# Weights as the stationary fp32 operand in an encoder step on eight cores

## The diff under test

All weights become the stationary operand, in fp32 and straight from where the transfer put them: tiles of 128x128, past which 72 (or 76) columns of activations go. The results have features on partitions, which is the form that the next matrix takes, so the conversions, splits and transposes go. Only v is still made with tokens on partitions, from two blocks with xn as the stationary operand. The ring has 15 slots of 1 MB; a slab comes in two transfers of 512 KB, and the w_down units (11 tiles, half of an output block's rows) come in one each, the last in three. A slot is free when TensorE has used it. The sums over features of the three RMS norms are now products with a matrix of ones, and the norm's factor is applied to x ahead of the matrices. w_down comes after all gate and up blocks, one output block of 128 features at a time.

```diff
+WHOLE = (0, SLAB // 2, SLAB)
+HALVES = (0, SLAB // 2, SLAB)
+def edges(n):
+    if n < FIRST_DOWN:
+        return HALVES if n < 2 else WHOLE
+    if n == UNITS - 1:
+        return (0, 5 * P, 8 * P, HALF_F)
+    return (0, HALF_F)
...
+RAW = 15
...
+            for n in range(UNITS):
+                slot, at = n % RAW, edges(n)
+                if n == 0:
+                    for i in range(2):
+                        sp.dma_start(xt[:, four(i), :].rearrange("p k n -> p (k n)"), x_t[i]).then_inc(xt_loaded[i], 16)
+                if n >= RAW:
+                    for i in range(pieces(n - RAW)):
+                        sp.wait_ge(loaded[slot][i], 16 * loads_to(n - RAW, i))
+                    sp.wait_ge(unit_used, n - RAW + 1)
+                src = slabs[n] if n < FIRST_DOWN else downs[n - FIRST_DOWN]
+                for i in range(pieces(n)):
+                    cut = slice(at[i], at[i + 1])
+                    sp.dma_start(w[:, slot, cut], src[:, cut]).then_inc(loaded[slot][i], 16)
...
-                        pe.matmul(out, hi[:, k], w_hi[:, n % RING, c], start=k == first_k, stop=False)
-                        pe.matmul(out, lo[:, k], w_hi[:, n % RING, c], start=False, stop=False)
-                    pe.wait_ge(lo_ready, pieces_to(n - 1) + piece + 1)
-                    for k, c in columns:
-                        done = pe.matmul(out, hi[:, k], w_lo[:, n % RING, c], start=False, stop=k == last_k)
...
+            def piece_there(n, column):
+                if column in edges(n)[:-1]:
+                    i = edges(n).index(column)
+                    pe.wait_ge(loaded[n % RAW][i], 16 * loads_to(n, i))
...
+            def tiles(name, moving):
...
+                rows, out = rows_of(name), psum(name)
+                for j in range(tiles_of(name)):
+                    n, first = FIRST_UNIT[name] + j // 2, j % 2 * KD * P
+                    for k in range(KD):
+                        at = first + k * P
+                        piece_there(n, at)
+                        if name in ("C0", "gate0") and j == 0 and k % KS == 0:
+                            pe.wait_ge(x_ready if name == "C0" else x2_ready, k // KS + 1)
+                        last = pe.matmul(out[:, j, :], w[:, n % RAW, at:at + P], moving[:, k, 0:rows],
+                                         start=k == 0, stop=k == KD - 1)
+                    if j % 2:
+                        last.then_inc(unit_used, 1)
+            def v_block(name):
+                bank_there(name)
+                for k in range(KD):
+                    n, at = FIRST_UNIT[name] + k // KS, k % KS * W
+                    piece_there(n, at)
+                    last = pe.matmul(z[:, bank(name), :], xn[:, k, :], w[:, n % RAW, at:at + W],
+                                     start=k == 0, stop=k == KD - 1)
+                    if k % KS == KS - 1:
+                        last.then_inc(unit_used, 1)
...
+                    out = mix[:, g // KS, g % KS * OWN:(g % KS + 1) * OWN]
+                    last = pe.matmul(out, v[:, g * P:(g + 1) * P], ws[:, g, :], start=True, stop=True)
...
+            def sum_squares(out, src, ks, first, final):
+                for k in ks:
+                    last = pe.matmul(out, ones[:], src[:, k, :], start=k == first, stop=k == final)
+                return last
+            def down(name):
+                bank_there(name)
+                out = z[:, bank(name), 0:OWN]
+                for k in range(KF):
+                    n, at = FIRST_UNIT[name] + k // (KF // 2), k % (KF // 2) * P
+                    piece_there(n, at)
+                    last = pe.matmul(out, w[:, n % RAW, at:at + P], hid[:, k, :], start=k == 0, stop=k == KF - 1)
+                    if k % (KF // 2) == KF // 2 - 1:
+                        last.then_inc(unit_used, 1)
...
+            for name in ("C0", "h0", "C1", "h1"):
+                tiles(name, xn)
+            for name in ("v0", "v1"):
+                v_block(name)
+            for name in ("u0", "u1", "B0", "B1"):
+                tiles(name, xn)
+            mixing()
+            for name in ("gA0", "gA1", "gB0", "gB1"):
+                tiles(name, xn)
+            pe.wait_ge(a_made, 2)
+            tiles("pa0", a)
+            pe.wait_ge(bconv_made, 2)
+            tiles("pb0", bconv)
+            tiles("pa1", a)
+            tiles("pb1", bconv)
+            pe.wait_ge(m_made, 2)
+            tiles("wo0", m)
+            tiles("wo1", m)
+            squares = sq[:].rearrange("p k n -> p (k n)")[:, 0:KD * OWN].rearrange("p (k n) -> p k n", k=KD)
+            for n in range(2):
+                pe.wait_ge(sq2_made, n + 1)
+                last = sum_squares(sum_2, squares, range(n * KS, (n + 1) * KS), 0, KD - 1)
+            last.then_inc(stat_done, 1)
+            for b in range(len(FF_TILES)):
+                tiles(f"gate{b}", x2n)
+                tiles(f"up{b}", x2n)
+            pe.wait_ge(h_made, len(FF_TILES))
+            for n in range(KD):
+                down(f"down{n}")
+                if n:
+                    pe.wait_ge(sq3_made, n)
+                    sum_squares(sum_3, squares, range(n - 1, n), 0, KD - 1)
+            pe.wait_ge(sq3_made, KD)
+            sum_squares(sum_3, squares, range(KD - 1, KD), 0, KD - 1).then_inc(stat_done, 1)
...
+            def inverse_root(n, src, rows):
...
+                dve.reciprocal(r, root[:, 0:rows])
+                link(dve.tensor_scalar(ms[:, 0:rows], src, 1.0 / D, EPS, ALU.mult, ALU.add))
+                link(dve.tensor_tensor(t, r, r, ALU.mult))
+                link(dve.tensor_tensor(t, t, ms[:, 0:rows], ALU.mult))
+                link(dve.scalar_tensor_tensor(fac[:, 0:rows], t, 3.0, r, ALU.subtract, ALU.mult))
...
+            inverse_root(2, sum_2, OWN)
+            for n in range(2):
+                dve.tensor_tensor(x2n[:, four(n), :], x2n[:, four(n), :], spread_tokens(KS, OWN), ALU.mult).then_inc(x2_ready, 1)
...
-                act.copy(w_hi[:, s % RING, at], w_raw[:, s % RAW, at]).then_inc(hi_ready, 1)
...
-                dve.tensor_tensor(w_lo[:, s % RING, at], w_raw[:, s % RAW, at], fbits(w_hi[:, s % RING, at]),
-                                  ALU.subtract).then_inc(lo_ready, 1)
```

More of the change, by code:

```diff
@@ L29 @@
 KD = D // P
-W = 512
-KS = 4
-SLAB = KS * W
+KF = D_FF // P
 GROUPS = 8
 TAPS = 3
[L38 to L73, removed]
@@ L76 @@
[L76 to L91, removed]
@@ L92 @@
[L92 to L105, removed]
@@ L143 @@
-NORM_MIX, NORM_FFN, CONV_W, STATE = 0, KD, 2 * KD, 2 * KD + TAPS * KD
+SLAB = 2048
+KS = 4
+W = 512
+HALF_F = KF // 2 * P
+IN_AT = {name: n * D for n, name in enumerate(("u", "v", "B", "C", "h", "gA", "gB"))}
+BLOCKS = ["C0", "h0", "C1", "h1", "v0", "v1", "u0", "u1", "B0", "B1", "gA0", "gA1", "gB0", "gB1",
+          "pa0", "pb0", "pa1", "pb1", "wo0", "wo1"]
+FF_TILES = [4, 4, 4, 4, 4, 2]
+FF_LAST = len(FF_TILES) - 1
+for _b in range(len(FF_TILES)):
+    BLOCKS += [f"gate{_b}", f"up{_b}"]
+BLOCKS += [f"down{_n}" for _n in range(KD)]
@@ new lines, with kind_of, number_of, tiles_of @@
+MATRIX = {"pa": "w_pa", "pb": "w_pb", "wo": "w_o", "gate": "w_gate", "up": "w_up"}
+def kind_of(name):
+    return name.rstrip("0123456789")
+def number_of(name):
+    return int(name[len(kind_of(name)):])
+def tiles_of(name):
+    return FF_TILES[number_of(name)] if kind_of(name) in ("gate", "up") else 4
+def units_of(name):
+    return 2 if kind_of(name) in ("v", "down") else tiles_of(name) // 2
+FIRST_UNIT, UNITS = {}, 0
+for _name in BLOCKS:
+    FIRST_UNIT[_name] = UNITS
+    UNITS += units_of(_name)
@@ new lines, with block_end, loads_to @@
+FIRST_DOWN = FIRST_UNIT["down0"]
+def block_end(name):
+    return FIRST_UNIT[name] + units_of(name)
+WHOLE = (0, SLAB // 2, SLAB)
[6 more added lines that the diff above has]
+    return (0, HALF_F)
+def pieces(n):
+    return len(edges(n)) - 1
+RAW = 15
+MAX_PIECES = 3
+def loads_to(n, i):
+    return sum(pieces(m) > i for m in range(n % RAW, n + 1, RAW))
+Z_BANKS = 5
@@ L166, in trunk_kernel @@
         lnb = sb("lnb", [P, D])
[L167 to L170, removed]
+        col = sb("col", [P, COLS])
+        gain = sb("gain", [P, NORMS])
+        ws = sb("ws", [P, GROUPS, OWN])
+        bs = sb("bs", [P, GROUPS, OWN])
+        u = sb("u", [P, KD, OWN])
+        c_sb = sb("c_sb", [P, KD, CONV])
         xc = sb("xc", [P, KD, CONV])
+        halo = sb("halo", [P, KD, 2 * HALO])
+        left = sb("left", [P, KD, 2 * HALO])
@@ L183, in trunk_kernel @@
-        ident = sb("ident", [P, P])
+        gates = sb("gates", [P, 2, KD, OWN])
+        a = sb("a", [P, KD, OWN])
+        m = sb("m", [P, KD, OWN])
+        m_b = sb("m_b", [P, KS, OWN])
+        x2 = sb("x2", [P, KD, OWN])
+        x2n = sb("x2n", [P, KD, OWN])
+        silu = sb("silu", [P, 2, KS, OWN])
+        hid = sb("hid", [P, KF, OWN])
+        y = sb("y", [P, KD, OWN])
+        ones = sb("ones", [P, P])
+        ms = sb("ms", [P, P])
+        root = sb("root", [P, P])
+        inv = sb("inv", [P, P])
@@ L210, in trunk_kernel @@
```

(275 more changed lines are left out.)

513 lines of the change are left out of this document (70 added, 443 removed).

## What the kernel has to compute

```python
def spatial_gate(v, w_s, b_s):
    ...
    ws = jnp.where(mask[None], w_s, jnp.zeros_like(w_s))
    out = jnp.einsum('gij,bcjgd->bcigd', ws, vr) + b_s.T[None, None, :, :, None]
    return out.reshape(bsz, n_chunks * GMLP_CHUNK, WIDTH_A)[:, :L]

def mixer(xn, conv_prev, w_in, ln_g, ln_b, w_s, b_s, conv_w, w_pa, w_pb, w_o):
    z = xn @ w_in
    u_a, v_a, bg, cg, hh, ga, gb = jnp.split(z, SPLIT_IDX, axis=-1)
    u = jax.nn.gelu(u_a, approximate=False)
    v = layernorm(jax.nn.gelu(v_a, approximate=False), ln_g, ln_b)
    a = u * spatial_gate(v, w_s, b_s)
    L = xn.shape[1]
    xc = jnp.concatenate([conv_prev, cg * hh], axis=1)
    conv = conv_w[0] * xc[:, :L] + conv_w[1] * xc[:, 1:L + 1] + conv_w[2] * xc[:, 2:]
    bconv = bg * conv
    m = jax.nn.sigmoid(ga) * (a @ w_pa) + jax.nn.sigmoid(gb) * (bconv @ w_pb)
    return m @ w_o, xc[:, -(CONV_WIDTH - 1):], v

def swiglu(x, w_gate, w_up, w_down):
    return (jax.nn.silu(x @ w_gate) * (x @ w_up)) @ w_down

def trunk(x, conv_states, ...):
    ...
        mo, c_new, v_rows = mixer(rmsnorm(x, norm_mix[l]), conv_states[l], ...)
        x = x + mo
        x = x + swiglu(rmsnorm(x, norm_ffn[l]), w_gate[l], w_up[l], w_down[l])
    ...
    return rmsnorm(x, norm_final), jnp.stack(new_conv), jnp.stack(new_v)
```

## The kernel as it stood

| What | Value |
|---|---|
| Time, median of 3 runs | 259.38 us (257.71 to 260.18) |
| Profiled execution: span of the slowest core | 254.0 us |
| Spans of the eight cores | 249.4 to 254.0 us |
| PE busy | 224.9 us (89%) |
| PEld busy | 132.8 us (52%) |
| DVE busy | 215.6 us (85%) |
| ACT busy | 183.1 us (72%) |
| DMA moved, mean | 77.96 MB, 307 GB/s |
| Chain that ended last | DMA 44%, DVE 22%, PE 18%, ACT 10% |

### Profiler output for the unedited kernel

One profiled execution on the slowest core, in us unless ns is written; L12 is line 12 of the kernel. 1 busy time (PEld: TensorE's weight loads), 2 busy tenths in 40 slices (PEclk: granted clock), 3 DMA queues, 4 the chain that ended last, 5 costly groups with the idle time before them and its releaser, 6 DMA issues.

```text
span 254.0 us, 3043 instructions; the slowest of 8 cores (249.4 to 254.0 us)
## 1 busy us (share of the span) xinstructions
PE 224.9 (89%) x986; PEld 132.8 (52%) x986; DVE 215.6 (85%) x252; ACT 183.1 (72%) x226; POOL 34.4 (14%) x29
## 2 busy tenths in 40 slices
PE   1599999857999996899999989999999999999990
PEld 1376554424766642546664645566664545547750
DVE  0688958899999798889999999999877879888894
ACT  1779768855858691699665798887685676686793
POOL 5105000081340398000000000000000000000001
PEclk9999999999999999999999999999999999999998
DMA  6999999999999999999999999999999999999801
GB/s 140 305 315 344 325 324 350 314 294 344 321 341 299 343 326 299 324 341 339 335 341 332 296 317 335 348 341 329 344 301 312 324 349 340 337 344 316 274 26 46
DMA packets 22231, 77.96 MB, mean 307 GB/s; under 512 B 2796, under 2 KB 2796, under 8 KB 22216
## 3 DMA queue, kind: packets, MB, share of 16 engines
q1 hardware_dynamic: 21684, 77.23, 93.3%
q0 software_dynamic: 304, 0.36, 0.4%
q10 hardware_dynamic: 228, 0.18, 0.3%
HBM read 77.42 MB, written 0.34 MB: 306 GB/s over the span
## 4 chain that ended last, share of the span: by engine, by line
DMA 44%; DVE 22%; PE 18%; ACT 10%; issue 4%; SPq 2%; ACTq 0%
DMA w_raw<-in_slabs_dram 44%; DVE w_lo L649 19%; ACT w_hi L507 6%; PE z L322 5%; PE z L317 4%; PE z L318 4%; PE acc L322 2%; PE acc L318 2%; PE acc L317 2%; SPq L289 1%; ACT L533 1%; ACT L529 1%; ACT silu L529 0%; ACT x_tok L568 0%; SPq L281 0%
## 5 line engine op out<-in xcount | busy, mean ns | idle before, releaser
L649 DVE TENSOR_TENSOR w_lo<-w_raw,w_hi 128x1024 fp32r<-128x1024 f32 (+1 forms) x156 | 185.3, 1221 | 25.6 <-ACT w_hi L507 24.4
L507 ACT CAST w_hi<-w_raw 128x1024 fp32r<-128x1024 f32 (+1 forms) x156 | 150.7, 994 | 43.0 <-DMA w_raw<-in_slabs_dram 39.3
L317 PE MATMUL z<-w_hi,xg_hi 128*72 128x512 f32 (+2 forms) x112 | 46.5, 415 | 5.3 <-ACT w_hi L507 5.2
L322 PE MATMUL z<-w_lo,xg_hi 128*72 128x512 f32 (+2 forms) x112 | 37.8, 413 | 8.5 <-DVE w_lo L649 8.1
L318 PE MATMUL z<-w_hi,xg_lo 128*72 128x512 f32 (+2 forms) x112 | 45.2, 403 | 0.0
L317 PE MATMUL z<-w_hi,a_hi 128*72 128x512 f32 (+1 forms) x112 | 42.2, 381 | 0.4 <-ACT w_hi L507 0.4
L318 PE MATMUL z<-w_hi,a_lo 128*72 128x512 f32 (+1 forms) x112 | 41.7, 377 | 0.0
L322 PE MATMUL z<-w_lo,a_hi 128*72 128x512 f32 (+1 forms) x112 | 33.5, 386 | 2.0 <-DVE w_lo L649 1.4
L322 PEld LDWEIGHTS z<-w_lo,xg_hi 128*72 128x72 f32 (+2 forms) x112 | 15.9, 154 | 23.4 <-DVE w_lo L649 17.3
L317 PEld LDWEIGHTS z<-w_hi,xg_hi 128*72 128x72 f32 (+2 forms) x112 | 17.4, 156 | 17.4 <-ACT w_hi L507 8.7
L322 PEld LDWEIGHTS z<-w_lo,a_hi 128*72 128x72 f32 x112 | 14.1, 141 | 15.2 <-DVE w_lo L649 9.8
(11 more groups left out here) (119 smaller groups left out, 174.1 us busy)
## 6 DMA issues: line engine op xcount, KB each, us to landing
w_raw<-in_slabs_dram SPq DMA_DIRECT2D x144, 512.0 KB, 15.8
w_raw<-in_slabs_dram SPq DMA_DIRECT2D x4, 256.0 KB, 15.5
xt<-in_x_t_dram SPq DMA_DIRECT2D x2, 256.0 KB, 5.5
ws<-in_ws_t_dram POOLq DMA_DIRECT2D x1, 288.0 KB, 8.9
out_y_dram<-u SPq DMA_DIRECT2D x1, 144.0 KB
out_y_dram<-u ACTq DMA_DIRECT2D x1, 144.0 KB
col<-in_cols_dram ACTq DMA_DIRECT2D x1, 36.0 KB, 4.2
out_v_dram<-v POOLq DMA_DIRECT2D x1, 32.0 KB, 6.7
```

The costliest lines, as they stand in the source:

```text
L317: pe.matmul(out, hi[:, k], w_hi[:, n % RING, c], start=k == first_k, stop=False)
L322: done = pe.matmul(out, hi[:, k], w_lo[:, n % RING, c], start=False, stop=k == last_k)
L507: act.copy(w_hi[:, s % RING, at], w_raw[:, s % RAW, at]).then_inc(hi_ready, 1)
L649: dve.tensor_tensor(w_lo[:, s % RING, at], w_raw[:, s % RAW, at], fbits(w_hi[:, s % RING, at]), ALU.subtract).then_inc(lo_ready, 1)
```

## Timing with the edit

Run time went up by 70.9%.

The kernel after the change takes 441.87 us (441.76 to 442.32, 4 runs), beside 258.62 us before in the same comparison: 1.709 times as long, 95% interval 1.704 to 1.714. In the profiled execution, of 441.85 us, the spans of the eight cores lie between 439.1 and 440.1 us.

What follows compares the result with a forecast made beforehand. The prediction took TensorE's weight loads as the bound: 243 us of tiles plus 14 us for v, 257 us; with 13, 10 and 9 us a span of 289 us, plus 5 us, 294 us, range 279 to 312 us.

Steps and rivals of the forecast that it cites:

- Loads, not passing columns, set the rate, 2 x 110 ns for a tile of 128x128: On TensorE, each fp32 weight tile needs two loads of 128 columns, about 110 ns each, longer than its 72 columns pass.
- 1,104 tiles at that price, 243 us: TensorE's time for all 128x128 weight tiles, at 2 x 110 ns each: 243 us, without the products for v.
- TensorE, at 257 us, becomes slower than the stream of 233 us: Tiles of 243 us and v products of 14 us make TensorE slower than the 76.5 MB weight stream, about 233 us.
- The estimates around it: Added to TensorE's 257 us: 13 until the first product, 10 of mid-kernel waits, 9 for the end, 5 between span and time.
- The rival, loads released every 65 ns and the stream as the bound, at 252 us: TensorE needs only some 160 us, the stream bounds again, tail 9 instead of 16 us: about 252 us; chance of faster 0.13.

## Review

### Why the prediction was wrong in size

The main cause of the measured time is TensorE's granted clock. The forecast was 294 us; the kernel took 441.87 us, beside 258.62 us before, because TensorE, which now sets the time, ran at 1.2 GHz for the first blocks (to about 70 us) and, on all eight cores, from 173 us to the end. About 1,470 of its passes (a tile of 128x128 in fp32 is two) took 211 ns instead of 111 ns, an estimate of 147 us. With 20 products that nobody reads put into TensorE's waits, and the rest of the kernel as it is, it took 306.65 us, and on seven of the eight cores the span was 297.3 to 299.0 us instead of 439 to 440 us. With the two waits in mid-kernel taken away by feeding the blocks behind them other data (the results are then others), the clock stayed at 1.00 from the blocks that make v on, and it took 315.9 us.

- **Loads, not passing columns, set the rate, 2 x 110 ns for a tile of 128x128.** The size was right at full clock: 360 passes in 40 us, 111 ns, with the loads busy for all of it. The Trainium skill, "TensorE: Matmul & The Clock Gate", section "LDWEIGHTS (loading the stationary operand)", puts a load's time down to its number of columns; by its figure an estimate is 107 ns for 128, and the trace agrees at full clock (111 ns). That the passing columns do not set it was measured: with 128 instead of 72, a pass took 109 ns in the stretch from 148 to 162 us. That it is the load, and not some other cost of each pass, was not tested: the new kernel and its variants load 128 columns every time.
- **1,104 tiles at that price, 243 us.** This is the step that failed: the price of the full clock was put on the whole kernel, and half clock had no place in the sum. The tiles took 394.6 us on core 3, 152 us more. The price came from stretches of the kernel before at full clock, which there held from some 16 us on to the tail, with 512 columns passing each load in most products. After the change, with 72, the clock was 0.50 until the two blocks that make v passed 512 columns by each load, then 1.00 for some 100 us, and 0.50 for good about 1 us after TensorE had resumed from a wait of 1.04 us. The same page of the Trainium skill, section "What's actually happening", says that "the default state is throttled, and activity releases the throttle"; the trace agrees in that the first blocks run at 0.50. But from 20 to 60 us, and again from 300 to 340 us, TensorE was busy all the time and the clock was still 0.50.
- **There was a sign of it ahead of the result.** In the kernel before, four fp32 transposes of 128 columns at 5.40 us lasted 1.09 us together, 0.22 us from one to the next, where the passes that mix v over the tokens, of as many columns, came 109 ns apart at 68 us. The slices of that kernel's profile gave the clock as full there; that its records of the clock had not yet begun is the likely reason, not a shown one.
- **TensorE, at 257 us, becomes slower than the stream of 233 us.** Right in kind: with the clock kept by filled waits, TensorE had no idle time from 180 to 260 us (core 3), and the transfers fell to 0.61 of their time in the second half of that. This is why the change loses even at full clock: 306.65 us beside 254.67 us for the kernel before on the same chip.
- **The estimates around it.** The first product came at 13.8 us, forecast 13 us. TensorE's waits and side products in mid-kernel were 9.5 us (waits of 1.04, 2.5 and 0.4 us, sums 3.6 us, mixing 1.9 us), forecast 10 us. From the last addition of w_down at 433.5 us to the end were 6.6 us, forecast 9 us. Time and span lie 1.75 us apart, not 5 us. The sum of these misses is small, and in part luck: the 10 us were met with the sums at half clock. 440 us of span less 147 us for the clock is 293 us, where 289 us was forecast.
- **The rival, loads released every 65 ns and the stream as the bound, at 252 us.** It did not happen: in no stretch did passes with 128 loaded weight columns come closer than 109 ns.

What was removed did go: VectorE's busy time fell from 215.6 to 30.4 us and ScalarE's from 183.1 to 22.8 us. With the clock kept, TensorE is the bound and the time is still above that of the kernel before, so it bought no time.

Left open: whether a wait between 0.4 us (after which the clock stayed) and 1.04 us (after which it fell) would have kept the clock with 72 columns; no run has one. With 128 columns the clock outlasted a wait of 1.0 us.

### What to carry to other kernels

Making the large operand the stationary one trades passes for loads: here a load of 128 fp32 columns and its pass took 111 ns at full clock, in which 128 columns would have gone by (109 ns) and only 72 did, so 44% of that room was left unused, and TensorE became the bound of a kernel that the stream of weights had bound. A price per instruction is a price at a granted clock: before it is multiplied by a thousand, look which clock its stretch had, and whether the new stream of instructions got that clock anywhere in a trace. If it may not, make a second sum at half clock, and keep TensorE from waiting: 20 useless products in its waits saved 135 us here.

### What the runs showed of the hardware

The profile can show a full clock where the passes come as at half clock. Core 3 after the change shows 1.00 from 20 to 60 us with 190 passes in 40 us; core 0, with the same 190, shows 0.50. The row of core 3 (columns: stretch, its length, busy time and count on PE, PEld, DVE, ACT, POOL; granted clock, DMA share, GB/s):

```profile
20.00:60.00 40.00, 40.00 (x190) 40.00 (x189) 0.85 (x5) 2.13 (x3) 2.14 (x2) 1.00 1.00 311
```

The distance between passes is the surer sign.

With 128 instead of 72 columns past each load there was a level between the two: 0.81 from 177 us to the end, 131 ns for each pass (core 1), on a run that had kept 1.00 with the same shapes from 20 to 164 us. The Trainium skill, "TensorE: Matmul & The Clock Gate", section "Seeing it yourself", tells of a peak-current limit at 13/16 (81.2%) for a whole die, which sets in soon after three of its cores run dense matmuls. The 0.81 is that number, and all eight cores had it from 180 to 290 us. The time does not agree: the same eight cores had run at 1.00 from 24 to 160 us. So that it is this limit is not shown, nor why it came only after 177 us; with 72 columns and the clock kept, 0.81 did not come at all.
